# Block 0's experts of a two-block diffusion model: tokens as the stationary operand, context in four column groups

## The chip, the cores and the metric

One core of one Trainium2 chip. The metric is the device time of one execution of the whole program, in microseconds (us). Engines are called as in the profile: PE (TensorE, with PEld for its weight loads), DVE (VectorE), ACT (ScalarE), POOL (GpSimd), SP (SyncE, which issues most DMAs).

## The reference

Two blocks work on 1024 latent tokens and 256 context tokens of width 1024, all float32. Each block has a mixer (block 0: windowed means, block 1: a gated linear recurrence) and then an expert-choice feed-forward. The part that matters here, for block 0 with both streams:

```
cap = 2 * n // 16                      # 128 latent slots, 32 context slots
aff = softmax(h @ w_router)
gates, idx = top_k(swap(aff), cap)     # every expert picks its tokens
xs = h[idx]
y  = (silu(xs @ w_gate) * (xs @ w_up)) @ w_down * gates
out = zeros.at[idx].add(y)             # x = x + g2 * out
```

There are 16 experts a block, with w_gate, w_up and w_down of 1024 x 1024 each, 12.6 MB an expert. Block 0 does this for latent and context tokens with the same weights, block 1 for latent tokens alone. The shifts, scales and gates (g2 among them) come from a conditioning vector times `mod_w`, whose columns the kernel calls strips.

## The kernel before

**Precision.** Products of float32 numbers are made of float32r matmuls: each operand is split into hi (a copy as float32r, by ACT) and lo (the rest, by DVE), and hi*hi, hi*lo and lo*hi are summed. Weights come in chunks of 1 MB (128 partitions x 2048), twelve an expert, into a ring of four `raw` buffers; hi and lo go to six places, `w_hi` and `w_lo`, four chunks ahead of PE (`LEAD`). DVE's subtraction frees the raw buffer.

**Block 0** (`experts_stage`, L801). Gate and up: the weights are the stationary operand (128 x 128) and 160 tokens (128 latent, 32 context) move: one pass of w_hi over 320 columns (x_hi and x_lo side by side), one of w_lo over 160 (L938). Each of the eight column blocks j is added up (ACT L1010, DVE L1086), passed through silu and product, and split for the down product. Down: hidden tokens are the stationary operand and 512 columns of weights move, three matmuls for latent (L956) and two for context (L963). The tokens are gathered from DRAM by POOL, the results scattered back with addition.

**Block 1** (`experts_by_rows`, L1135). Tokens are the stationary operand in all three products. A chunk holds two rows of k of one matrix, and `products` makes twelve matmuls of 512 columns of it (L1251). Gate, up and hidden stand token by token, so tokens and hidden have to be turned by PE transposes (L1230, L1239), in two groups of four, into the two PSUM banks `turned`; ACT and DVE copy and split each group. The down product of expert e-1 follows the gate and up products of expert e. Six raw buffers (`RowRing`, L1107), freed by DVE's subtraction. The order of each engine's work is written out by hand in steps t = 0 to 11 of a round.

**Strips** (`Strips`, L224). Each strip is two chunks of `mod_w`. Its product (L271) is a plain float32 matmul with two stationary columns and 512 moving ones, in four column groups: group q writes PSUM partitions 32q and on. `norm_stage` (L403) of block 1, which follows block 0's experts, does one such product a tile beside its own work; its SP issues x first, then all strips. ACT copies a strip out ahead of the squares of a later tile.

## Time and profile before

| | us |
|---|---|
| median of 3 runs (lowest, highest) | 2341.27 (2335.73, 2342.16) |
| profiled execution | 2337.58 |
| its span | 2335.9 |
| PE busy in the span | 2044.5 (88%) |
| DVE busy | 1683.3 (72%) |
| ACT busy | 1260.2 (54%) |
| POOL busy | 300.9 (13%) |
| block 0's experts, PE at work | 253.7 to 1102.7 |
| block 1's experts, PE at work | 1740 to 2300 |

The mean granted clock of PE was 0.927 over the span. Busy time counts an engine's own instructions, so a busy PE is not PE at its peak; the stretches between the two expert stages are norms, the recurrence and the choice of tokens.

### The profile page before, as it was taken

To read this page: it belongs to the slowest core of one execution; us is meant where nothing else is said; L and a number is where in the kernel's file an instruction comes from. 1 tells how busy PE (TensorE), PEld (TensorE's weight loads), DVE (VectorE), ACT (ScalarE), POOL (GpSimd) and SP (SyncE) were. 2 spreads that over 40 slices of the span, in tenths; PEclk is the share of its full clock that TensorE was granted. 3 is DMA by queue.
4 is the path that set the end of the run, shared out by engine and by line. 5 is a ranking of instruction groups with operands and counts; after the bars stand their busy time and mean duration, and the time that the engine had idled before them with its cause. 6 is when DMAs were issued, how large, how long until landed. Compare 5 with 4: busy or idle time off the path is not lost. (4 is left out here: it accounts for less than half of the span.)

```text
span 2335.9 us, 31007 instructions
## 1 busy us (share of the span) xinstructions
PE 2044.5 (88%) x11380; PEld 1696.4 (73%) x11380; DVE 1683.3 (72%) x1980; ACT 1260.2 (54%) x1277; POOL 300.9 (13%) x130
## 2 busy tenths in 40 slices
PE   7876799999999999998459999649749999999993
PEld 4653788889999988887237777538528888888882
DVE  1467687878888888776246778642698999999993
ACT  4231555555555555553346776720337777777772
POOL 0000122222222222221000011000000111111110
PEclk9888899999999999999559999869869999999996
DMA  8529788787888888773741122030569999999995
GB/s 310 176 109 339 245 263 265 249 263 246 268 267 272 268 264 264 257 257 102 277 120 34 35 63 77 27 153 1 190 250 376 395 392 396 400 391 389 407 350 162
DMA packets 253109, 558.77 MB, mean 239 GB/s; under 512 B 12064, under 2 KB 164856, under 8 KB 228472
## 3 DMA queue, kind: packets, MB, share of 16 engines
q1 hardware_dynamic: 241143, 516.00, 61.2%
q0 software_dynamic: 11904, 41.95, 6.9%
q8 instruction: 39, 0.64, 0.1%
q14 instruction: 23, 0.18, 0.0%
HBM read 511.78 MB, written 46.14 MB: 239 GB/s over the span
## 5 line engine op out<-in xcount | busy, mean ns | idle before, releaser
L938 PE MATMUL moe_gu<-moe_x,moe_w_hi 128*128 128x320 f32 x2048 | 526.9, 343 | 0.9 <-DVE moe_x L1036 0.9
L1029 DVE TENSOR_TENSOR moe_w_lo<-raw,moe_w_hi 128x2048 fp32r<-128x2048 f32 x192 | 437.8, 2288 | 66.7 <-ACT moe_w_hi L983 66.7
L938 PE MATMUL moe_gu<-moe_x,moe_w_lo 128*128 128x160 f32 x2048 | 452.4, 241 | 0.0
L938 PEld LDWEIGHTS moe_gu<-moe_x,moe_w_lo 128*128 128x128 f32 x2048 | 380.0, 191 | 0.6
L938 PEld LDWEIGHTS moe_gu<-moe_x,moe_w_hi 128*128 128x128 f32 x2048 | 368.5, 189 | 2.5 <-DVE moe_x L1036 1.1
L983 ACT ACTIVATE moe_w_hi<-raw 128x2048 fp32r<-128x2048 f32 x192 | 364.7, 1909 | 1.5 <-PEq L105 1.5
L1325 DVE TENSOR_TENSOR moe_w_lo<-raw,moe_w_hi 128x2048 fp32r<-128x2048 f32 x128 | 289.6, 2287 | 18.7 <-ACT moe_w_hi L1285 18.5
L1285 ACT ACTIVATE moe_w_hi<-raw 128x2048 fp32r<-128x2048 f32 x128 | 245.4, 1918 | 66.9 <-PE moe_up_sum L1251 23.8
L956 PE MATMUL moe_y_sum<-moe_w_hi,moe_h 128*128 128x512 f32 x512 | 201.5, 394 | 0.0
L900 POOL DMA_INDIRECT x_lat<-moe_y,index_t x16 | 89.1, 5571 | 664.8 <-DVE moe_y_ctx L1070 664.8
L1325 DVE TENSOR_TENSOR moe_w_lo<-row_raw,moe_w_hi 128x2048 fp32r<-128x2048 f32 x64 | 146.4, 2291 | 27.2 <-ACT moe_w_hi L1285 27.2
L1010 ACT ACTIVATE moe_part<-moe_gu 128x320 f32<-128x320 f32 x128 | 56.2, 439 | 192.5 <-PE moe_gu L938 192.5
L1285 ACT ACTIVATE moe_w_hi<-row_raw 128x2048 fp32r<-128x2048 f32 x64 | 122.6, 1916 | 29.5 <-PE moe_y_sum L1251 17.2
L956 PEld LDWEIGHTS moe_y_sum<-moe_w_hi,moe_h 128*128 128x128 f32 x512 | 96.2, 188 | 39.0
L1251 PE MATMUL moe_y_sum<-moe_w_hi,moe_h_hi 128*128 128x512 f32 x256 | 101.8, 398 | 2.9 <-issue 2.9
L1251 PE MATMUL moe_gate_sum<-moe_w_hi,moe_x_hi 128*128 128x512 f32 x256 | 102.0, 399 | 1.9 <-DVE moe_x_lo L1332 1.9
L963 PE MATMUL moe_y_ctx_sum<-moe_w_lo,moe_h 128*32 128x512 f32 x256 | 101.0, 395 | 0.0
L1251 PE MATMUL moe_gate_sum<-moe_w_hi,moe_x_lo 128*128 128x512 f32 x256 | 100.5, 392 | 0.0
L963 PE MATMUL moe_y_ctx_sum<-moe_w_hi,moe_h 128*64 128x512 f32 x256 | 100.4, 392 | 0.0
L1251 PE MATMUL moe_gate_sum<-moe_w_lo,moe_x_hi 128*128 128x512 f32 x256 | 100.4, 392 | 0.0
L1251 PE MATMUL moe_y_sum<-moe_w_hi,moe_h_lo 128*128 128x512 f32 x256 | 100.3, 392 | 0.0
L1251 PE MATMUL moe_y_sum<-moe_w_lo,moe_h_hi 128*128 128x512 f32 x256 | 100.1, 391 | 0.0
(279 smaller groups left out, 4038.7 us busy)
## 6 DMA issues: line engine op xcount, KB each, us to landing
raw<-in_moe_w_up SPq DMA_DIRECT2D x126, 1024.0 KB, 7.4
raw<-in_moe_w_gate SPq DMA_DIRECT2D x98, 1024.0 KB, 7.0
raw<-in_moe_w_down SPq DMA_DIRECT2D x96, 1024.0 KB, 6.8
raw<-in_mod_w SPq DMA_DIRECT2D x48, 1024.0 KB, 7.6
row_raw<-in_moe_w_down SPq DMA_DIRECT2D x32, 1024.0 KB, 7.0
row_raw<-in_moe_w_gate SPq DMA_DIRECT2D x30, 1024.0 KB, 7.9
raw<-in_lru_w_in SPq DMA_DIRECT2D x8, 1024.0 KB, 7.2
x<-in_x SPq DMA_DIRECT2D x4, 1024.0 KB, 10.1
```

Of the source, the lines that this page charges most:

```text
L900: nc.gpsimd.indirect_dma_start(to, bass.IndirectOffsetOnAxis(ap=index, axis=0), add[:], None, compute_op=ALU.add).then_inc(added_s, 16)
L938: last = nc.tensor.matmul(out[:, 0:cols * slots], w[at][:, col:col + P], x[:, k, 0:cols, :], start=k == 0 and n == 0, stop=k == KC - 1 and ...
L956: last = nc.tensor.matmul(y_sum[c][:], a, b, start=k == 0 and n == 0, stop=k == KC - 1 and n == 2)
L963: last = nc.tensor.matmul(y_ctx_sum[0:rows * SLOTS_CTX, BANK * c:BANK * (c + 1)], a, b, start=k == 0 and n == 0, stop=k == KC - 1 and n == 1)
L983: nc.scalar.activation(w_hi[s % PLACES][:], core.raw[(first + s) % RING][:], ACT.Copy).then_inc(hi_done, 1)
L1010: nc.scalar.activation(part[j % 2][:], gu_view(j, 1), ACT.Copy).then_inc(part_done, 1)
L1029: nc.vector.tensor_tensor(w_lo[s % PLACES][:], core.raw[(first + s) % RING][:], w_hi[s % PLACES][:].bitcast(F32), ALU.subtract).then_inc(c ...
L1251: last = nc.tensor.matmul(sums[:, n, :], a[:, k, :], w[:, cols], start=k == 0 and m == 0, stop=k == KC - 1 and m == 2)
L1285: nc.scalar.activation(w_hi[place][:], ring.raw[(static(e, t) + LEAD) % ring.PLACES][:], ACT.Copy)\
L1325: nc.vector.tensor_tensor(w_lo[place][:], ring.raw[(static(e, t) + LEAD) % ring.PLACES][:], w_hi[place][:].bitcast(F32), ALU.subtract).the ...
```

## The change

Block 0's experts now run through `experts_by_rows` as well; `experts_stage` and its loader are gone. With `context` given, the function does the following.

- Latent tokens: as in block 1, twelve float32r matmuls of 512 columns a chunk.
- Context tokens: not split. Their 32 slots are the stationary operand, the raw float32 chunk moves, and the 1024 output columns are cut into four quarters, one for each column group of the array, so that `sum_ctx` holds [4 x 32, 256] in one bank. They are gathered and scattered as 128 rows of 256 numbers (index 4 * token + quarter, which the choice stage prepares).
- The raw buffers are freed by PE (`used`), not by DVE, since PE reads them; block 0 now has six of them, as block 1 has. The split runs three steps ahead (`LEAD` 3); block 1 keeps four.
- `turned` is one bank: two groups of latent transposes and one of context go through it one after another, for tokens and for hidden.
- When PE has used chunk 190 of 192, SP issues the first two strips of block 1's norm; `norm_stage` then issues strips from the third on.
- In both blocks chunk rows are now `(k p)` instead of `(p k)`: two pieces of 4 KB a partition instead of one of 8 KB, and the transposes read 128 neighbouring columns instead of every eighth. The turns of tokens and hidden are spread over several steps in both blocks.

The diff, cut to its core:

```diff
-        return w.rearrange("e (k p) f -> p e k f", p=P)[:, ds(e, 1), :, 256 * (s // 2):256 * (s // 2) + 256]
...
 def norm_stage(...):
                 if beside:
-                    for j in range(beside.count):
+                    for j in range(2, beside.count):
                         beside.load(sp, j)
...
 def choice_stage(...):
-                    nc.vector.tensor_copy(core.index_t[:, 32:48], lists[:, 1, 32:48]).then_inc(placed, 1)
+                    nc.vector.tensor_scalar(core.index_t[:, 32:48], lists[:, 1, 32:48], 1.0 * GROUPS, quarter[:], ALU.mult,
+                                            ALU.add).then_inc(placed, 1)
...
-                if ring:
-                    chunk_done(core, sp, core.chunks - 1)
-                    for s in range(ring.PLACES):
-                        ring.load(sp, block, s, s)
-                else:
-                    for s in range(RING):
-                        load_expert_chunk(core, sp, block, core.chunks, s)
+                chunk_done(core, sp, beside.first + 2 * beside.count - 1)
+                for s in range(min(8, ring.PLACES)):
+                    ring.load(sp, block, s, s)
...
 def row_chunk(io, block, s, e):
-    return w.rearrange("e (p k) f -> p e k f", p=P)[:, ds(e, 1), 2 * (s % 4):2 * (s % 4) + 2, :]
+    return w.rearrange("e (k p) f -> p e k f", p=P)[:, ds(e, 1), 2 * (s % 4):2 * (s % 4) + 2, :]
...
 def experts_by_rows(core, name, block, ring, g2_rows, x_lat, context=None, following=None):
-    PLACES, LEAD = 6, 4
+    PLACES, LEAD = (6, 3) if context else (6, 4)
+    QUARTER = D // GROUPS
+    TURNS = 3 if context else 2
...
+        freed = used if context else lo_done
         def bank(g):
-            return turned[:, g, :].rearrange("p (k m) -> p k m", k=4)
+            return turned[:, 0 if context else g, :].rearrange("p (k m) -> p k m", k=4)
...
+                if following:
+                    sp.wait_ge(freed, EXPERTS * EXP_CHUNKS - ring.PLACES + RING)
+                    for j in range(2):
+                        following.load(sp, j)
...
+                def products_ctx(e, t, tokens, c):
+                    w = ring.raw[static(e, t) % ring.PLACES]
+                    for kk in range(2):
+                        k = 2 * c + kk
+                        for q in range(GROUPS):
+                            first = D * kk + QUARTER * q
+                            last = nc.tensor.matmul(sum_ctx[GROUP_ROWS * q:GROUP_ROWS * (q + 1), 0, 0:QUARTER],
+                                                    tokens[:, k % 2, k // 2, :], w[:, first:first + QUARTER], start=k == 0,
+                                                    stop=k == KC - 1)
                     last.then_inc(used, 1)
...
                     for t in range(4):
                         products(e, t, x_hi, x_lo, gate_sum, t)
+                        if context:
+                            if t == 0 and more:
+                                wait(pe, y_ctx_ready, e - 1)
+                            products_ctx(e, t, x_ctx_t, t)
+                            if t == 0 and more:
+                                turn_hidden(e - 1, 2)
                     wait(pe, h_made, e * 2)
                     for t in range(4, 8):
                         products(e, t, x_hi, x_lo, up_sum, t - 4)
-                    last_round = isinstance(e, int) and e == LAST
-                    if not last_round:
-                        turn_tokens(e + 1)
-                    if len(steps) > 8:
-                        pe.wait_ge(h_ready, e * 2)
+                        if context:
+                            if t == 4:
+                                pe.wait_ge(silu_ctx_done, e + 1)
+                            products_ctx(e, t, x_ctx_t, t - 4)
+                        if t >= 6 and not last_round:
+                            turn_tokens(e + 1, t - 6)
+                    if more:
+                        pe.wait_ge(h_ready, e * TURNS)
                         wait(pe, y_ready, e * 2 - 2)
                         for t in range(8, EXP_CHUNKS):
                             products(e, t, h_hi, h_lo, y_sum, t - 8)
-                    turn_hidden(e, e if last_round else e + 1)
+                            if context:
+                                if t == 8:
+                                    pe.wait_ge(h_ctx_made, e + 1)
+                                products_ctx(e, t, h_ctx_t, t - 8)
+                                if t == 8 and not last_round:
+                                    turn_tokens(e + 1, 2)
+                            if t >= 10:
+                                turn_hidden(e, t - 10, e if last_round else e + 1)
...
     # with context, turn_tokens and turn_hidden of group g wait until group g - 1 is copied out of the bank
...
                     for t in steps:                      # ACT; DVE's lo copies follow in the same steps
-                        if t == 1 and (not isinstance(e, int) or e > 0):
-                            hidden_hi(e - 1)
+                        if t < TURNS and not first_round:
+                            hidden_hi(e - 1, t)
                         if t == 5:
                             gate(e)
-                        if t == 9 and not (isinstance(e, int) and e == LAST):
-                            tokens_hi(e + 1)
+                        if 8 <= t < 8 + TURNS and not last_round:
+                            tokens_hi(e + 1, t - 8)
                         weights_hi(e, t)
```

## Rows read from the trace of the kernel before

**Rows 1.** Windows: length, busy time of PE, PEld, DVE, ACT, POOL, PE clock, DMA share, GB/s.
```profile
253.70:1102.70 849.00, 848.97 (x5616) 757.41 (x5616) 675.47 (x964) 466.63 (x506) 175.18 (x60) 1.00 0.79 254
...
1800.00:2200.00 400.00, 400.00 (x1857) 334.05 (x1856) 368.51 (x232) 299.43 (x198) 54.18 (x23) 1.00 1.01 394
```

**Rows 2.** One line's instructions, block 0's latent results: durations, first and last start.
```profile
L1060 DVE SCALAR_TENSOR_TENSOR moe_y<-moe_y_sum,gate_t,g x32: 741/747/752, 309.9 to 1103.4; 128x512 f32<-128x512 f32 x32
```

**Rows 3.** Block 1: silu's line; then the timeline of PE (start, duration, idle before).
```profile
L1301 ACT ACTIVATE moe_silu_g<-moe_gate_sum x16: 1027/1032/1032, 1753.7 to 2261.6; 128x1024 f32<-128x1024 f32 x16
...
1766.65 1.13 PE L1239 MATMUL moe_turned<-ident,moe_hidden 128*128 128x128 f32 x8 [1.78 <-DVE moe_x_lo L1332]
...
1801.24 1.04 PE L1239 MATMUL moe_turned<-ident,moe_hidden 128*128 128x128 f32 x8
1802.04 0.48 PE L1251 MATMUL moe_gate_sum<-moe_w_hi,moe_x_hi 128*128 128x512 f32 x1
1802.35 0.39 PE L1251 MATMUL moe_gate_sum<-moe_w_lo,moe_x_hi 128*128 128x512 f32 x1
```

**Rows 4.** Timeline of PE and PEld around two strips' products in column groups.
```profile
99.58 1.90 PE L271 MATMUL mod_rows<-raw,silu_c 128*2 128x512 f32 x16
101.41 3.72 PE L1600 MATMUL pool_y<-w_pool,pooled 128*128 128x256 f32 x16
104.97 0.95 PE L287 MATMUL mod_cols<-pick,mod_row 128*128 128x2 f32 x8
...
200.20 0.11 PEld L271 LDWEIGHTS mod_rows<-raw,silu_c 128*2 128x2 f32 x8
...
200.20 0.61 PE L271 MATMUL mod_rows<-raw,silu_c 128*2 128x512 f32 x4
```

**Rows 5.** Weight loads of two widths by line, durations in ns.
```profile
L956 PEld LDWEIGHTS moe_y_sum<-moe_w_hi,moe_h x512: 186/188/192, 289.2 to 1101.6; 128*128 128x128 f32 x171
...
L963 PEld LDWEIGHTS moe_y_ctx_sum<-moe_w_lo,moe_h x256: 107/108/108, 290.0 to 1101.8; 128*32 128x32 f32 x128
```

**Rows 6.** Groups by line: splits and copies of block 1 (busy, mean ns, idle before).
```profile
L1325 DVE TENSOR_TENSOR moe_w_lo<-raw,moe_w_hi 128x2048 fp32r<-128x2048 f32 x128 | 289.6, 2287 | 18.7 <-ACT moe_w_hi L1285 18.5
L1285 ACT ACTIVATE moe_w_hi<-raw 128x2048 fp32r<-128x2048 f32 x128 | 245.4, 1918 | 66.9 <-PE moe_up_sum L1251 23.8 <-PE moe_gate_sum L1251 19.3 <-PEq L105 12.6
...
L1338 DVE TENSOR_TENSOR moe_h_lo<-moe_turned,moe_h_hi 128x512 fp32r<-128x512 f32 x32 | 20.5, 682 | 2.2 <-ACT moe_h_hi L1296 2.2
...
L1296 ACT ACTIVATE moe_h_hi<-moe_turned 128x512 fp32r<-128x512 f32 x32 | 17.4, 596 | 21.3 <-PE moe_turned L1239 21.3
```

**Rows 7.** Timeline of PE at the start of block 0's experts.
```profile
248.00 1.12 PE L915 MATMUL moe_gu<-ident,moe_xg 128*128 128x128 f32 x4 [8.28 <-DMA moe_xg<-h_lat,index_t]
...
253.67 0.63 PE L938 MATMUL moe_gu<-moe_x,moe_w_hi 128*128 128x320 f32 x1 [0.93 <-DVE moe_x L1036]
```

**Rows 8.** Timeline of DVE, POOL and SP's queue at that stage's end.
```profile
1102.71 1.41 DVE L1060 SCALAR_TENSOR_TENSOR moe_y<-moe_y_sum,gate_t,g 128x512 f32<-128x512 f32 x2 [15.12 <-PE moe_y_ctx_sum L963]
...
1108.99 1.34 POOL L900 DMA_INDIRECT x_ctx<-moe_y_ctx,index_t  x1 [0.30 <-issue]
...
1119.62 0.89 SPq L472 DMA_DIRECT2D x1a<-x_lat  x2
```

**Rows 9.** Timeline of PE and ACT in the norm behind it.
```profile
1128.73 3.68 PE L628 MATMUL norm1a_turned<-ident,norm1a_h 128*128 128x128 f32 x16 [26.06 <-DVE norm1a_h L571]
1137.95 1.89 PE L271 MATMUL mod_rows<-raw,silu_c 128*2 128x512 f32 x8 [5.54 <-DMA raw<-in_mod_w]
...
1143.01 1.05 ACT L502 ACTIVATE norm1a_squares<-x1a 128x1024 f32<-128x1024 f32 x1
```

**Rows 10.** DMA: L136's landing, x_ctx's load (KB, us to landing), a window.
```profile
DMA to landing us min/median/max: 4.7/6.0/19.1
...
x1a<-x_ctx SPq DMA_DIRECT2D x1, 1024.0 KB, 14.6
...
1127.00:1130.00 3.00, 1.26 (x6) 1.27 (x7) 1.79 (x4) 2.13 (x6) 0.00 (x0) 0.50 1.02 418
```

More of the change, by code:

```diff
@@ L648, in _, with choice_stage @@
                                             core.ident[0:EXPERTS, 0:EXPERTS])
-def choice_stage(core, name, block, logits, streams, beside, early, g2, ring=None):
+def choice_stage(core, name, block, logits, streams, beside, early, ring, g2, g2_ctx=None):
     nc = core.nc
@@ L759, in _ @@
                     beside.copy_out(act, j)
-                for s in range(streams):
-                    act.wait_ge(spread_made, s + 1)
-                    nc.scalar.activation(g2[:, s, :], spread[:].rearrange("p n m -> p (n m)"), ACT.Copy).then_inc(row_made, 1)
+                act.wait_ge(spread_made, 1)
+                nc.scalar.activation(g2[:, 0, :], spread[:].rearrange("p n m -> p (n m)"), ACT.Copy).then_inc(row_made, 1)
+                if streams == 2:
+                    act.wait_ge(spread_made, 2)
+                    for q in range(GROUPS):
+                        rows, first = slice(GROUP_ROWS * q, GROUP_ROWS * (q + 1)), BANK // 2 * (q % 2)
+                        nc.scalar.activation(g2_ctx[rows, :], spread[rows, q // 2, first:first + BANK // 2], ACT.Copy)
             @blk.tensor
@@ L1112, in __init__ @@
-    def __init__(self, core, stack):
-        self.core = core
-        self.raw = core.raw + [stack.enter_context(core.nc.sbuf_tensor(f"row_raw{i}", [P, CHUNK], F32, side="right"))
+    def __init__(self, core, stack, block, places):
+        self.core, self.PLACES = core, places
+        self.raw = core.raw + [stack.enter_context(core.nc.sbuf_tensor(f"row{block}_raw{i}", [P, CHUNK], F32, side="right"))
                                for i in range(self.PLACES - RING)]
-        self.landed = [stack.enter_context(core.nc.semaphore(f"row_landed{i}")) for i in range(self.PLACES)]
-        self.freed = stack.enter_context(core.nc.semaphore("row_freed"))
@@ L1119, in load @@
-    def load(self, sp, block, at, s, e_of=0, e=0):
+        self.landed = [stack.enter_context(core.nc.semaphore(f"row{block}_landed{i}")) for i in range(self.PLACES)]
+    def load(self, sp, block, at, s, e_of=0, e=0, freed=None):
         if not (isinstance(e, int) and at < self.PLACES):
-            sp.wait_ge(self.freed, e * EXP_CHUNKS + (at - self.PLACES + 1))
+            sp.wait_ge(freed, e * EXP_CHUNKS + (at - self.PLACES + 1))
         place = at % self.PLACES
@@ L1220, in _ @@
                 pool.wait_ge(scattered, 16 * EXPERTS)
+                if context:
+                    pool.wait_ge(scattered_ctx, 16 * EXPERTS)
             @blk.tensor
             def _(pe):
[L1224 to L1231 removed]
@@ new lines, in turn_hidden @@
+                def turn_hidden(e, g, of_tokens=None):
+                    if not context:
+                        pe.wait_ge(x_ready, of_tokens * TURNS + (g + 1))
+                    elif g == 0:
+                        pe.wait_ge(x_ready, of_tokens * TURNS + TURNS)
+                    else:
+                        pe.wait_ge(h_ready, e * TURNS + g)
+                    if g == 0:
+                        pe.wait_ge(h_made, e * 2 + 2)
+                    if g == 2:
+                        pe.wait_ge(h_ctx_made, e + 1)
+                        for m in range(2):
+                            last = nc.tensor.transpose(turned[:, 0, P * m:P * m + P], hidden_ctx[:, P * m:P * m + P],
+                                                       core.ident[:])
+                    else:
@@ L1299, in gate @@
                     act.wait_ge(used, number(e, 3) + 1)
+                    if context:
+                        wait(act, h_ctx_made, e)
+                        nc.scalar.activation(silu_ctx[:], sum_ctx[:, 0, 0:QUARTER], ACT.Silu).then_inc(silu_ctx_done, 1)
                     wait(act, h_made, e * 2)
@@ L2061, in program @@
                            + [(x[:, spans[1], :], x_dram[1].rearrange(tokens, p=P))],
-                           beside=strips, prefetch=lambda sp: [load_lru_chunk(core, sp, core.chunks, 0, i) for i in range(RING)])
+                           beside=strips[3], prefetch=lambda sp: [load_lru_chunk(core, sp, core.chunks, 0, i) for i in range(RING)])
             lru_stage(core, t_hi, t_lo, core.decay)
@@ L2083, in tile_pairs, with feed_forward_choice @@
     return [(x[:, 0:2, :], src[:, 0:2, :]), (x[:, 2:T_LAT, :], src[:, 2:T_LAT, :])]
-def feed_forward_choice(core, block, streams, x, rows, g2, seed, beside, early, ring=None, rstd=None):
+def feed_forward_choice(core, block, streams, x, rows, seed, beside, early, ring, g2, g2_ctx=None, rstd=None):
     nc, io = core.nc, core.io
@@ L2094, in feed_forward_choice @@
                    prefetch=lambda sp: [beside.load(sp, j) for j in range(early)])
-        choice_stage(core, f"choice{block}", block, logits, streams, beside, early, g2, ring)
+        choice_stage(core, f"choice{block}", block, logits, streams, beside, early, ring, g2, g2_ctx)
 _INS = ("x", "ctx", "vecs", "mod_b", "band", "mod_w", "pool_w", "lru_w_in", "lru_wa", "lru_wx", "lru_w_out",
```

512 lines of the change are left out of this document (169 added, 343 removed).

## Prediction

> **What bounds the kernel now.** I read the windows view by stage first. In block 0's expert stage, 253.7 to 1102.7, PE is busy all 849.0 us at a granted clock of 1.00, with DVE at 675, ACT at 467 and a DMA share of 0.79; in block 1's, over 400 us, PE is again busy all the time and the DMA share is 1.01 [rows 1]. So PE's instruction stream sets the length of both, and a change of block 0's stream is worth what it takes off that stream. The chain of waits that ended last only holds the final norm; it says nothing about these stages. One expert of block 0 takes (1102.7 - 309.9) / 15 = 52.85 us, from the first results of the first expert to those of the last [rows 2].
>
> **The change, part by part.**
>
> *Latent rows.* The new stream multiplies them as block 1 does: twelve matmuls of 512 columns a chunk, twelve chunks an expert. Block 1's silu starts at 1753.7 in the first round and at 2261.6 in the last, 507.9 us and 176 chunks later (8 + 14 x 12) [rows 3]. In it lie 30 turns of eight transposes, 0.80 us each to the next matmul start, which itself takes 0.31 until the one behind it, 0.09 more than the others (2.72 / 12, below), so 0.89 [rows 3], and one stall of 1.8 [rows 3]. (507.9 - 26.7 - 1.8) / 176 = 2.72 us a chunk; 192 chunks make 522.2 us.
>
> *Context rows.* Each chunk gets eight plain float32 matmuls, 32 stationary columns and 256 moving ones, in four column groups. Nothing of this size is in the trace, but the modulation strips have the same pattern with 512 columns: 16 records start 1.83 us before the next matmul (99.58 to 101.41), four at a time side by side, as the four that start together at 200.20 show [rows 4]. A record is half a float32 product and streams its 512 columns twice, 0.43 at 2.4 GHz; four batches are 1.71, so getting into this form and out costs 0.12. With 256 columns a batch streams for 0.213, four make 0.85, with 0.12 that is 0.97 us a chunk, 186.2 us in all. Bounds: if nothing ran side by side it would be 16 records at the 0.2225 of the 256-column float32 matmuls (101.41 to 104.97 for 16) [rows 4], 3.56 us; if entering were free, 0.85. I take 0.97, the row with the same form.
>
> The new stationary is 32 columns wide where the strips' is 2. A load of 128 columns is recorded at 188 ns, one of 32 at 108 [rows 5], so 0.83 ns a column, 27 ns for 32. Four fit into a batch of 213 ns if they run ahead of it. The row shows eight loads within 0.11 us, that is those of a second batch begun while the first streams [rows 4], so I count them at nothing. If they weren't hidden, 16 x 0.027 = 0.43 us a chunk, 82 us in all.
>
> The Trainium skill's page TensorEngine Tiling (Array Packing), section Tiling Modes (Key Properties), says that changing the tiling mode drains the TensorE; this kernel does so 192 times. The trace agrees that there is a price, and it is the 0.12 above, going in and out together, between float32 neighbours.
>
> *Transposes.* 20 an expert (8 + 2 for tokens, 8 + 2 for hidden), in groups of 4, 4 and 2. From 0.80 for eight plus about 0.09 for coming back, I take 0.5 for four and 0.3 for two: 2.6 us an expert, 41.6 us.
>
> *Start.* Tokens now turn through one PSUM bank, one group after another: from 248.00 [rows 7] 1.1 of transposes, 0.6 and 0.68 of copies [rows 6], the same again, then 0.5 and 0.4, with 0.1 at each of six hand-overs: 254.8, against 253.67 now [rows 7]. The first expert pays 3.4 us more than the others (309.9 - 253.67 - 52.85) because PE comes out of idling at the lower clock; that stays. Behind the first eight chunks nothing lies between the turns, so each waits for ACT, DVE and the product: 0.5 + 0.6 + 0.4 for the tokens' end, up to 1.4 for the product, 1.5 for the first hidden group, some 5.0 us (block 1 with two banks: 1.8 [rows 3]). At the end two hidden turns follow each other: 3.0.
>
> *Split three steps ahead, raw freed by PE.* When PE is through with chunk n-6, the load of n goes out, lands 6.0 us later (median now) [rows 10], and is split in 1.9 + 2.3 us [rows 6]: 10.2. PE reaches chunk n five chunks of 3.7 later, 18.5. A load may take 14 us before it stalls PE, so nothing is counted for it. What is tight is the small copy between two turns: it can queue behind one split (4.2 + 0.6 + 0.68, against one chunk of 3.7), 0 to 1.8 us in two places of each expert, 0 to 57 us. The split is usually over by then, as landing at 6.0 puts it ahead of PE's chunk end; I take 0.4 an expert, 6.0. Queued behind such a copy are the next weights, which have two chunks of slack. DVE has 12 x 2.29 plus copies, products and results (about 6.5) an expert, 34 of 47 us, ACT about 27.5 of 47 [rows 6], so neither becomes the bound. DMA moves the same bytes in 47 us instead of block 1's 34.7.
>
> Sum: 522.2 + 186.2 + 41.6 + 3.4 + 5.0 + 3.0 + 6.0 = 767.4 us from 254.8, so PE ends at 1022.2 instead of 1102.7: **-80.5 us**.
>
> *Tail of the stage.* Now the second scatter, the context's, is issued at 1108.99, 6.3 us after PE's end at 1102.7, and the next stage's loads go at 1119.62 [rows 8]. After: 0.4 and 1.5 us of results, the context scatter first, the latent one about 2.6 after PE's end. That is -3.7 if the last issue decides, and less if the latent scatter, four times the rows then, lands later than the context's: between 0 and -3.7, I take **-3.0**. The strips' four loads go out two chunks before the end, when no expert's load is left, and lie beside this.
>
> *First strips early.* In the next norm, PE is done with two tiles at 1132.4 and waits until 1137.95 for a strip, the strip's product takes 3.6 us, and ACT squares tile 2 only behind its copy, at 1143.01 [rows 9]. With the strip there, the product starts at 1132.4 and ACT at 1136.7: **-6.3 us**. The cover behind it is thin: x itself lands at 1120.55 + 14.6 = 1135.2 [rows 10]. Below: -1, if x comes later behind the strips' bytes; they have landed by then.
>
> *Block 1* runs through the same function: its weights come in two 4 KB pieces a partition instead of one of 8 KB. Loads of 4 KB rows ran at 418 GB/s with a share of 1.02 [rows 10], block 1 at 394 with 1.01 [rows 1], so I count nothing; but as its share is at 1.01, a rate lower by 1% would be 5 us. Its turns are split into four groups an expert, two more returns to the f32r matmuls of 0.09 each: **+2.5 us** (0 to 5). The extra list copies and memsets of the choice are under 1 us and lie in DVE's chain; they go into the range.
>
> Total: -80.5 - 3.0 - 6.3 + 2.5 = -87.3. The profiled execution took 2337.6 (span 2335.9 and 1.7 around it), 3.7 below the median of the runs, 2341.3. 2337.6 - 87.3 = 2250.3; I say 2251.
>
> **Rivals.**
> A. *The small copies queue behind the splits* in every expert: 57 instead of 6 us, 2302. For it: one bank, and three steps ahead instead of four. Against: the slack computed above, and in block 1 ACT waits for PE all the time, not PE for ACT [rows 1, 6].
> B. *Everything hidden*: no price for changing form (-23), no late copies (-6): 2222. Against it is the 0.12 of the strips.
> C. *Loads of the column groups are not hidden.* 82 us more, 2333: the gain is gone but for a few us. The page TensorE: Matmul & The Clock Gate of the Trainium skill, section The mechanism, says that a weight load overlaps matmuls in flight only when its row group differs; all four column groups here use all rows. Its figure in section LDWEIGHTS, columns / 1.2 ns, gives the same 27 ns. Against: the eight early loads in the strips, and the 128-column float32 loads of 188 ns that stay hidden under matmuls 0.2225 apart [rows 4, 5].
> D. *The column groups run side by side only two at a time* with 32-wide operands: a chunk's context costs 8 x 0.213 + 0.12 = 1.83 us, +165: 2416, slower than before. It becomes slower from 0.97 + 87 / 192 = 1.42 us a chunk on. For it: no row has 32-wide float32 stationaries. Against: batches of four in all strips. One at a time would be 3.56 us, 2748.
>
> **How the numbers follow.** Forecast 0.68, A 0.13, B 0.09, C 0.05, D 0.05. The range of 8 in 10 takes in B and A with the tail above it: 2220 to 2312 (the forecast's own: 2230 to 2285, from the late copies, the round without cover and block 1's DMA). No change is within 0.3%, 7 us, about what a measurement of this kernel can tell. Faster: forecast, A, B and half of C, 0.92; same: half of C, 0.03; slower: D, 0.05.
>
> **What would show it.** The results of the block 0 stage 47.3 us apart, 12 x 3.69 + 2.6 + 0.4 (first to last about 710 us instead of 793). Column-group matmuls of 256 columns in batches 0.21 apart, and 0.97 us between the last f32r matmul of a chunk and what follows; 1.4 would be C, 1.8 D. PE waiting for token or hidden copies more than 0.4 us an expert would be A. PE's first strip product of the norm directly behind the second tile's transposes. Block 1's silu 33.9 us apart, as now; more means that 4 KB pieces cost. What would make the prediction wrong most is the form of the context matmuls, as each 0.1 us there is 19 us.

## The result, and the profile after

The changed kernel takes 2300.96 us (median of 4 runs, 2298.14 to 2302.0) where the kernel before took 2338.5 beside it: a ratio of 0.9837, 95% interval 0.9816 to 0.9857. It is faster by 37.5 us (1.6%), where 87 were forecast. 2251 was too low by 50 us; the time is inside the range of 2220 to 2312. The profiled execution took 2301.7 with a span of 2299.6, 36.3 less than the span before.

Where the span went, in stretches that both traces have (us; "forecast" is the prediction's term):

| stretch | before | after | moved | forecast |
|---|---|---|---|---|
| to the first product of block 0's experts | 253.67 | 252.95 | -0.7 | +1.1 |
| from there to PE's end in that stage | 849.0 | 815.7 | -33.3 | -81.6 |
| to the next stage's first load | 16.9 | 15.5 | -1.5 | -3.0 |
| from there to the first LRU product | 98.1 | 87.2 | -10.9 | -6.3 |
| LRU to block 1's first silu | 536.0 | 542.7 | +6.7 | 0 |
| silu to silu, block 1 | 507.9 | 511.4 | +3.5 | +2.5 |

Behind the last silu both take 74.3. Windows of the kernel after (columns as in [rows 1]):

```profile
252.90:1068.60 815.70, 801.11 (x5686) 532.54 (x5686) 520.44 (x345) 427.71 (x316) 105.76 (x60) 0.99 0.82 266
300.00:900.00 600.00, 594.37 (x4271) 395.69 (x4269) 393.22 (x263) 323.90 (x240) 83.14 (x47) 1.00 0.85 277
```

PE is still the engine that is busy nearly all the time, at a granted clock of 1.00 (2.4 GHz) from 300 to 900. So the stage is long because PE's stream is. One chunk and the beginning of the next, PE's timeline (start, duration) and PEld's:

```profile
502.07 0.39 PE L1005 MATMUL moe_gate_sum<-moe_w_hi,moe_x_lo 128*128 128x512 f32 x1
502.38 1.07 PE L1017 MATMUL moe_sum_ctx<-raw,moe_x_ctx_t 128*32 128x256 f32 x16
503.39 0.50 PE L1005 MATMUL moe_gate_sum<-moe_w_hi,moe_x_hi 128*128 128x512 f32 x1
503.73 0.40 PE L1005 MATMUL moe_gate_sum<-moe_w_lo,moe_x_hi 128*128 128x512 f32 x1
503.97 0.40 PE L1005 MATMUL moe_gate_sum<-moe_w_hi,moe_x_lo 128*128 128x512 f32 x1
...
506.37 0.85 PE L1017 MATMUL moe_sum_ctx<-row_raw,moe_x_ctx_t 128*32 128x256 f32 x12
...
502.38 0.59 PEld L1017 LDWEIGHTS moe_sum_ctx<-raw,moe_x_ctx_t 128*32 128x32 f32 x16 [0.35 <-issue]
503.38 0.19 PEld L1005 LDWEIGHTS moe_gate_sum<-moe_w_hi,moe_x_hi 128*128 128x128 f32 x1 [0.41 <-issue]
```

A visit is PE's stay in the column groups, here the 16 records of a chunk's context products. A chunk is 506.37 - 502.38 = 3.99 us, forecast 3.69. The latent products alone take the forecast 2.72 (experiment 1), so the context costs 1.27 and not 0.97. It is spread over both crossings: the last f32r matmul before the visit takes 0.31 to the next start instead of 0.227 (+0.09), the visit itself 1.01 instead of the 0.85 of streaming, the first f32r matmul behind it 0.34 instead of 0.227 (+0.11), and the ten behind that 0.06 more together. PEld shows why it isn't hidden: the weight loader stands idle for 0.35 us ahead of the visit's first load, which begins only with the visit's first matmul (502.38), and again 0.41 ahead of the first 128-column load behind it. In the f32r stream each load begins with the matmul before its own.

Small copies do not hold up PE as rival A has it. The waits of 300 to 1040 (total, times, longest):

```profile
PE moe_sum_ctx L1017 <- DVE moe_y_ctx L1168: 6.2, 8, 1.1
...
ACT moe_w_hi L1081 <- DMA raw<-in_moe_w_up: 110.8, 43, 5.3
ACT moe_w_hi L1081 <- DMA row_raw<-in_moe_w_gate: 60.6, 27, 2.9
```

PE's one wait of note is 6.2 us for the context's results of the expert before, which must have left the bank. That ACT waits for landings is new; PE has the slack for it.

In the norm, the first strip's product is directly behind the second tile's transposes, where before PE was idle for 5.54 us [rows 9]:

```profile
1093.02 3.67 PE L611 MATMUL norm1a_turned<-ident,norm1a_h 128*128 128x128 f32 x16 [24.40 <-DVE norm1a_h L554]
1096.63 2.02 PE L253 MATMUL mod_rows<-raw,silu_c 128*2 128x512 f32 x16
```

### The profile page after: what moved, and what is told of

It is laid out like the page before. It is cut to its first block and busy times, and to the rows that moved or that the text cites. A ratio compares the mean times of both kernels' runs of the same rounds, so it can differ in the third digit from the quotient of the medians.

```text
span 2299.6 us, 29771 instructions
## 1 busy us (share of the span) xinstructions
PE 2002.2 (87%) x11444; PEld 1471.5 (64%) x11444; DVE 1522.7 (66%) x1362; ACT 1219.0 (53%) x1088; POOL 242.8 (11%) x130
## 5 line engine op out<-in xcount | busy, mean ns | idle before, releaser
L1134 DVE TENSOR_TENSOR moe_w_lo<-raw,moe_w_hi 128x2048 fp32r<-128x2048 f32 x256 | 582.0, 2287 | 195.2 <-ACT moe_w_hi L1081 195.0
L1081 ACT ACTIVATE moe_w_hi<-raw 128x2048 fp32r<-128x2048 f32 x256 | 489.6, 1914 | 204.4 <-DMA raw<-in_moe_w_up 116.7
L1134 DVE TENSOR_TENSOR moe_w_lo<-row_raw,moe_w_hi 128x2048 fp32r<-128x2048 f32 x128 | 291.6, 2289 | 127.4 <-ACT moe_w_hi L1081 125.7
L1081 ACT ACTIVATE moe_w_hi<-row_raw 128x2048 fp32r<-128x2048 f32 x128 | 245.0, 1916 | 117.1 <-DMA row_raw<-in_moe_w_gate 63.4
L1005 PE MATMUL moe_y_sum<-moe_w_hi,moe_h_hi 128*128 128x512 f32 x512 | 211.1, 412 | 3.9 <-issue 2.8
L1005 PE MATMUL moe_gate_sum<-moe_w_hi,moe_x_hi 128*128 128x512 f32 x512 | 212.0, 414 | 2.2 <-DVE moe_x_lo L1140 1.7
L1005 PE MATMUL moe_up_sum<-moe_w_hi,moe_x_hi 128*128 128x512 f32 x512 | 208.6, 407 | 0.0
L1005 PE MATMUL moe_gate_sum<-moe_w_lo,moe_x_hi 128*128 128x512 f32 x512 | 203.3, 397 | 0.0
L1005 PE MATMUL moe_up_sum<-moe_w_lo,moe_x_hi 128*128 128x512 f32 x512 | 200.7, 392 | 0.0
L1005 PE MATMUL moe_up_sum<-moe_w_hi,moe_x_lo 128*128 128x512 f32 x512 | 199.8, 390 | 0.0
L1005 PEld LDWEIGHTS moe_y_sum<-moe_w_hi,moe_h_hi 128*128 128x128 f32 x512 | 97.1, 190 | 29.9 <-issue 12.5
```

What stands on the lines that cost most here:

```text
L1005: last = nc.tensor.matmul(sums[:, n, :], a[:, k, :], w[:, cols], start=k == 0 and m == 0, stop=k == KC - 1 and m == 2)
L1081: nc.scalar.activation(w_hi[place][:], ring.raw[(static(e, t) + LEAD) % ring.PLACES][:], ACT.Copy)\
L1134: nc.vector.tensor_tensor(w_lo[place][:], ring.raw[(static(e, t) + LEAD) % ring.PLACES][:], w_hi[place][:].bitcast(F32), ALU.subtract).the ...
```

## The experiments

The question was where 51 us of the forecast gain went, above all the 46.4 by which PE ends later than forecast (1068.6 against 1022.2). The theory came to be that a visit of the column groups between 128-wide f32r matmuls has a fixed price, whatever is in it. The rivals: the products or the narrow weight loads themselves are dear; or the ring of six places and its landings set a floor. "Stage" below is the time from the first product of block 0's experts to the last, 815.7 in the kernel after.

**1. Fewer visits, work left out.** The context's products are done in one chunk of each four (the others of them are left out, so three quarters of that work are missing, and PE's last latent matmul frees those chunks).

```diff
+                    if c > 0:
+                        return
-                                                    stop=k == KC - 1)
+                                                    stop=kk == 1)
```

> Left out: the context products of three chunks in four (48 visits to the column groups stay of 192); PE's last latent matmul then frees the chunk. In the changed kernel a chunk without a transpose takes 3.99 us of PE (502.38 to 506.37), where 2.72 + 0.97 = 3.69 was forecast. Theory V (the miss is the price of a visit, 1.27 instead of 0.97): chunks without context fall to 2.72-2.75, those with it stay at 3.99, and the whole is 144 x 1.27 = 183 us shorter, about 2118. Rival W (a visit costs 0.97 and the rest are waits for weights, which the new ring of buffers freed by PE brings): chunks without context stay above 2.9, and the whole falls by under 145 us, to 2155 or more. If DMA becomes the bound at the shorter chunk, ACT's waits for landings grow and PE waits for DVE's lo parts.

Measured: 2217.26 us (one run), a stage of 734.5. A chunk without a visit is as forecast (its f32r matmuls start 0.227 apart, eight of them from 506.18 to 507.99: 2.72 for twelve), but the stage got shorter by 81 us and not by 183. What gave it back is in the waits of 300 to 900:

```profile
PE moe_turned L972 <- DVE moe_x_lo L1142: 34.4, 13, 3.3
PE moe_turned L992 <- DVE moe_h_lo L1147: 13.4, 13, 1.3
PE moe_sum_ctx L1019 <- DVE moe_y_ctx L1170: 12.1, 13, 1.5
```

PE now stands for the small copies, 2.6 us each for the tokens' ones. So rival A's mechanism exists; at 3.99 us a chunk its cover holds, at 2.72 it doesn't. The run can't price a visit, since the waits hide it.

**2. Narrow stationaries.** The same visits with 2 stationary columns a group, not 32 (30 of 32 context rows are left out).

```diff
-  sum_ctx[GROUP_ROWS * q:GROUP_ROWS * (q + 1), 0, 0:QUARTER], tokens[:, k % 2, k // 2, :]
+  sum_ctx[GROUP_ROWS * q:GROUP_ROWS * q + 2, 0, 0:QUARTER], tokens[:, k % 2, k // 2, 0:2]
```

> Changed in the computation: only 2 of the 32 context slots are multiplied, so the stationaries of the column groups are 2 columns wide as those of the strips, with the same 256 moving columns (and one memset of the sum bank at the start). Theory L (loads of 32 columns are exposed, four of 27 ns in each batch): the 16 records take 0.43 us less, 1.00 falls to below 0.65 or to the 0.85 of pure streaming. Theory F (only the first batch's four loads are exposed, as nothing can be loaded ahead while the array changes its form): 1.00 falls by about 0.1 to 0.90, 192 x 0.1 = 19 us in all. Theory S (the switch itself costs, whatever the width): 1.00 to 0.97 or no change, under 6 us.

Measured: 2299.01 us (one run), a stage of 809.6. A visit starts at 503.90 and the next at 507.82: 3.92 us a chunk, 0.07 less, between theory F (0.1) and theory S (at most 0.03). The width of the loads is not the cost; rival C is out.

```profile
503.90 1.04 PE L1017 MATMUL moe_sum_ctx<-raw,moe_x_ctx_t 128*2 128x256 f32 x16
507.82 0.40 PE L1017 MATMUL moe_sum_ctx<-row_raw,moe_x_ctx_t 128*2 128x256 f32 x4
```

**3. The same streaming without column groups.** Two plain float32 matmuls, 128 stationary columns and 256 moving ones, stand for the eight (its output is another product, and only one group of columns is read).

```diff
-   for q in range(GROUPS):
-       ... sum_ctx[GROUP_ROWS * q:GROUP_ROWS * (q + 1), ...], tokens[:, k % 2, k // 2, :], w[:, first:first + QUARTER]
+   nc.tensor.matmul(sum_ctx[:, 0, 0:QUARTER], tokens[:, k % 2, :, :] (as 128 columns), w[:, D * kk:D * kk + QUARTER])
```

> Changed in the computation: the context product of a chunk is two plain float32 matmuls with 128 stationary and 256 moving columns (4 records, each streaming its 256 columns twice, 0.85 us in all as in the column groups), so PE never changes its tiling. Theory P (the 0.42 us that a visit costs above 0.85 come from going between float32r and float32): the chunk stays near 3.9. Theory T (they come from changing the tiling): it falls to 2.72 + 0.89 = 3.6, 75 us less in all. If both have a share: the first f32r matmul behind it shows 0.31-0.34 to the next one either way, and what disappears is what the tiling costs.

Measured: 2251.06 us (one run), a stage of 770.7, 45 less than after.

```profile
503.61 0.39 PE L1005 MATMUL moe_up_sum<-moe_w_hi,moe_x_lo 128*128 128x512 f32 x1
503.84 1.02 PE L1015 MATMUL moe_sum_ctx<-raw,moe_x_ctx_t 128*128 128x256 f32 x4
504.51 0.58 PE L1005 MATMUL moe_up_sum<-moe_w_hi,moe_x_hi 128*128 128x512 f32 x1
504.93 0.40 PE L1005 MATMUL moe_up_sum<-moe_w_lo,moe_x_hi 128*128 128x512 f32 x1
...
507.47 0.81 PE L1015 MATMUL moe_sum_ctx<-raw,moe_x_ctx_t 128*128 128x256 f32 x3
...
503.61 0.85 PEld L1015 LDWEIGHTS moe_sum_ctx<-raw,moe_x_ctx_t 128*128 128x128 f32 x4
```

A chunk is 3.63, 0.91 above 2.72. Four float32 records at 0.216, the spacing of plain ones of this size in the kernel before (96.03 to 99.27 in the section on the steps), are 0.86. So going from f32r to float32 and back costs 0.05. The loads begin at 503.61 here, one matmul ahead of the visit. So the 0.36 us a chunk that the kernel after has on top, and its idle loader, come with the column groups. Of 192 x 0.36 = 69 us the stage shows 45, as PE now waits 9.8 us for the context's results and 4.5 for its silu between 300 and 900 (5.6 and nothing in the kernel after), and four transposes behind a visit add 0.44 us here where they add 0.34 there.

**4. Pairs.** The context's products of two chunks stand behind the second one, 96 visits, all else as after.

```diff
-                        if context:
+                        if context and t % 2:
...
-                            products_ctx(e, t, x_ctx_t, t)
+                            products_ctx(e, t - 1, x_ctx_t, t - 1)
+                            products_ctx(e, t, x_ctx_t, t)
```

> The context products of two chunks are done together, after the second chunk's latent products, everywhere: 96 visits instead of 192, the same matmuls. Raw buffers are freed two at a time. If a visit has a fixed price of 0.42 us above its 0.85 of streaming (entry 0.09, first batch and exit 0.15, first f32r matmul 0.11, slower next ones 0.05), 96 x 0.42 = 40 us go if all of it is fixed, 96 x 0.35 = 34 if the 0.05 and a part of the 0.15 belong to the matmuls: 2261 to 2267 against 2301 of the changed kernel. If the price is per matmul (exposed loads), nothing goes. Against it works the ring: a chunk is freed up to one chunk later, so a landing of 7.5 plus 4.2 of splitting has 14.7 us instead of 18.5; if that is too little, PE waits for lo parts and gives some back.

Measured: 2297.26 us (ratio to before 0.9832, 0.9796 to 0.9868), a stage of 812.4: hardly better than after. The PE stream did get shorter, but PE was busy for only 571.79 of 600 us, where the kernel after has 594.37. PE itself stood for the small copies. ACT, ahead of them, waited for the context's transposes, which stand a chunk later here, and for landings (waits of 300 to 900):

```profile
PE moe_turned L972 <- DVE moe_x_lo L1143: 14.1, 12, 1.5
PE moe_turned L992 <- DVE moe_h_lo L1148: 13.7, 12, 1.9
ACT moe_w_hi L1084 <- DMA raw<-in_moe_w_up: 82.2, 36, 4.6
ACT moe_h_ctx_t L1097 <- PE moe_turned L988: 44.9, 12, 6.2
ACT moe_x_ctx_t L1090 <- PE moe_turned L969: 39.8, 12, 3.7
```

Either could have made the copies late and eaten the gain; experiments 5 to 7 tell them apart.

**5. Fours, with a ring that can hold them.** The context's products of four chunks stand together, 48 visits. The latents' last product of a chunk releases its split weights through its own semaphore, and only the chunk place waits for the context; twelve chunk places and three of split weights (as much SBUF), split two ahead. The context's transposes stay where they were.

```diff
-    PLACES, LEAD = (6, 3) if context else (6, 4)
+    PLACES, LEAD = (3, 2) if context else (6, 4)
+    # ring.raw: six more places, 12 in all
...
-                    if not context:
-                        last.then_inc(used, 1)
+                    last.then_inc(lat_used, 1)
...
+                def products_ctxs(e, t, tokens, c):
+                    if c % OF == OF - 1:
+                        for i in range(OF - 1, -1, -1):
+                            products_ctx(e, t - i, tokens, c - i)
```

> Context products of four chunks together (48 visits of the column groups instead of 192); the latents' products release the split weights through a semaphore of their own, twelve chunk places and three places of split weights instead of six and six (as much SBUF), split two steps ahead, and the context's turned tokens stay early. Theory S (every visit of the column groups costs a fixed 0.40 us beside 0.87 us of streaming; TensorE alone sets the stage, and the pairs lost their gain only to waits that the pairs themselves made, since the places were freed in twos and the context's transposes came one chunk later): the stage is shorter by 144 x 0.40 = 58 us than the kernel after, 2243 us in all, moe_w_hi waits little for landings. Rival W (landings and the splitting of the weights set a floor of about 3.85 us a chunk once TensorE is quicker): 2295 us or more, with TensorE waiting for moe_w_lo or the ACT queue for landings. Rival L (with three places and a lead of two the splits come late after every small copy): TensorE idle at the chunks behind a turn, up to 1 us each, 2280 us or more.

Measured: 2243.36 us (2241.8 to 2243.51, ratio to before 0.9596, 0.9566 to 0.9625), a stage of 755.2. PE is busy all of 600 us and waits for nobody there:

```profile
300.00:900.00 600.00, 600.00 (x4618) 448.21 (x4618) 432.24 (x286) 349.45 (x259) 66.17 (x52) 1.00 0.81 296
...
505.72 3.66 PE L1023 MATMUL moe_sum_ctx<-raw,moe_x_ctx_t 128*32 128x256 f32 x64
509.31 0.66 PE L979 MATMUL moe_turned<-ident,moe_xg 128*128 128x128 f32 x4
...
954.06 3.66 PE L1023 MATMUL moe_sum_ctx<-moe_more_raw,moe_x_ctx_t 128*32 128x256 f32 x64
968.76 0.62 PE L1023 MATMUL moe_sum_ctx<-raw,moe_x_ctx_t 128*32 128x256 f32 x5
```

A visit of 64 records lasts 3.59 us, 0.90 a chunk. Where no transposes lie between two visits, four chunks take 968.76 - 954.06 = 14.70 us, where four with a visit each take 15.96 in the kernel after. 48 times these 1.26 are 60 us, and the stage is 60.5 shorter. This version beats both kernels, by 95 and by 58 us. Rivals W (a floor of landings and splits) and L (splits too late) are out for it: the DMA moved 296 GB/s over the same 600 us, more than the 277 of the kernel after, and neither PE nor ACT waited for a landing or a split.

**6. Pairs in this ring; 7. pairs in the old ring, with the latents' semaphore and early transposes; 8. one visit a chunk in this ring.**

```diff
-                OF = 4
+                OF = 2                                        # 6 and 7
+                OF = 1                                        # 8
...
+    PLACES, LEAD = (6, 3) if context else (6, 4)              # 7, with six chunk places
```

> The same places and semaphores as the kernel of fours, with the context products of two chunks together (96 visits). Theory S: 96 x 0.40 = 38 us less than the kernel after, 2262 us, 19 us above the fours. Rival W: the same time as the fours, about 2295 us. Rival L: 2280 us or more in both.

> Pairs again, with the places of the kernel after (six chunk places, six of split weights, three ahead), but the split weights are released by the latents' last product and the context's transposes stand one chunk earlier than in the first pairs, where ACT waited 3.5 us twice an expert for them. If these late transposes had eaten the gain of the first pairs, 2262 us as for theory S; if the six chunk places, freed in twos, had eaten it (landings late), 2290 us or more, with ACT still waiting for landings of moe chunks.

> The context's products chunk by chunk as in the kernel after, with the places and semaphores of the kernel of fours (twelve chunk places, three of split weights). Theory S: the places alone are worth only what TensorE waited in the kernel after, 5 to 10 us: 2293 us. Rival R (the places brought most of what fours and pairs won): 2275 us or less.

| visits | places chunk / split | us | stage | PE busy, 300 to 900 |
|---|---|---|---|---|
| 48 (fours) | 12 / 3 | 2243.36 | 755.2 | 600.00 |
| 96 (pairs) | 12 / 3 | 2269.41 | 783.2 | 598.93 |
| 96, early transposes | 6 / 6 | 2313.02 | 829.5 | 566.55 |
| 192 | 12 / 3 | 2331.13 | 845.2 | 579.05 |
| 192 (the kernel after) | 6 / 6 | 2300.96 | 815.7 | 594.37 |

The pairs in the new ring came 7 us above their expectation. Their stage is 28 us longer than that of the fours, where 19 were expected for 48 more visits. Visits make 18 of the 28: two pairs without transposes take 15.06 us, one four 14.70. Most of the rest lies at 28 places of the pairs, 0.2 to 0.3 us each, where the context's transposes come one chunk behind four latent ones. With the tokens' transposes, PE waits for DVE's small copy (567.96 + 0.68) and starts the context's 0.45 us after the last f32r matmul, where the fours have 0.23. With the hidden ones, the f32r product behind the four starts 0.74 us after them (0.41 in the fours), and the profile does not show for what it waits:

```profile
567.96 0.68 DVE L1157 TENSOR_TENSOR moe_x_lo<-moe_turned,moe_x_hi 128x512 fp32r<-128x512 f32 x1
568.69 0.44 PE L976 MATMUL moe_turned<-ident,moe_xg_ctx 128*128 128x128 f32 x2
...
389.30 0.66 PE L999 MATMUL moe_turned<-ident,moe_hidden 128*128 128x128 f32 x4
390.04 0.49 PE L1012 MATMUL moe_gate_sum<-moe_w_hi,moe_x_hi 128*128 128x512 f32 x1
```

The pairs in the old ring are worse than the first pairs, so not the late transposes but the six chunk places, freed in twos, ate the gain (from 400 to 900 ACT waited 109.0 us for the up chunks' landings, up to 9.2 each, and PE 26.3 for the small copies). And I was wrong on the last: with 192 visits the new ring loses 30 us where I had 8 to gain, and neither theory had that. A chunk without transposes takes the same 3.99 us in it (median of 131). The loss lies again at the 28 places of the context's transposes, which start 1.3 to 1.4 us after the last f32r matmul. Three places and a lead of two are too few there. Waits of 400 to 900, 192 visits:

```profile
PE moe_turned L995 <- DVE moe_h_lo L1162: 9.7, 10, 1.0
PE moe_turned L976 <- DVE moe_x_lo L1157: 8.4, 9, 0.9
...
ACT moe_w_hi L1093 <- PE moe_gate_sum L1012: 93.4, 40, 3.2
```

ACT may start a split only when PE is through with the chunk three before, and the small copy is queued behind that split: rival L, or A under another name. In the fours, 3.6 us of context after each fourth chunk may let ACT and DVE catch up; no run shows that alone. So the new ring alone brings no gain, and in one ring fewer visits mean a shorter stage: the number of visits brought the gain of the fours, with places to hold the chunks.

**9. Twice the visits.** The kernel after, with each chunk's latent products cut in halves and half of the context's products behind each: the same products, 384 visits.

```diff
+                            products_ctx(e, t, x_ctx_t, t, (0,))
+                            products(e, t, x_hi, x_lo, gate_sum, t, (1,))
+                            products_ctx(e, t, x_ctx_t, t, (1,))
```

> The kernel after, with each chunk's latent products cut in two halves and the context's eight column-group products of a half behind each: the same products and the same loads, 384 visits of the column groups instead of 192. Theory S (a visit costs 0.45 us whatever it holds, from 3.99 us a chunk alone, 7.53 us for a pair and 3.59 us of context in a four): plus 192 x 0.45 = 86 us, less some 8 us of waits that a slower TensorE covers: 2380 us. Rival P (the price goes with the products themselves, and the fours and pairs won by something else, as the places): 2300 us, no change.

Measured: 2366.42 us (ratio to before 1.0121, 1.0079 to 1.0163), a stage of 881.0. 65.3 us for 192 more visits is 0.34 each, and the timeline has a visit every 2.17 us, 4.34 a chunk, 0.35 more than 3.99:

```profile
502.43 0.64 PE L1017 MATMUL moe_sum_ctx<-row_raw,moe_h_ctx_t 128*32 128x256 f32 x8
503.00 0.50 PE L1005 MATMUL moe_y_sum<-moe_w_hi,moe_h_hi 128*128 128x512 f32 x1
503.34 0.40 PE L1005 MATMUL moe_y_sum<-moe_w_lo,moe_h_hi 128*128 128x512 f32 x1
...
504.60 0.64 PE L1017 MATMUL moe_sum_ctx<-row_raw,moe_h_ctx_t 128*32 128x256 f32 x8
```

The price is the visit's: rival P (no change) is out. Its size was 0.35 where I had put 0.45. PE waited for others only 6.5 us between 400 and 900.

**10. The norm's strips alone.** The kernel after without its early strips.

```diff
-        ..., (g2_ctx[:], core.x_ctx), strips[3])
+        ..., (g2_ctx[:], core.x_ctx))
-                for j in range(2, beside.count):
+                for j in range(beside.count):
```

> The kernel after without its edit on the strips: the norm stage loads all its strips itself, as before. Theory E (the early strips alone brought the norm stage's 10.9 us, which is more than the 6.3 us forecast since the later strips move up too and TensorE's clock is higher): from the end of block 0's experts to the first product of the LRU stage 98 us instead of 87.2, total 2312 us. Rival C (6.3 us are the strips', the rest is the clock of the run): 93.5 us, total 2307 us.

Measured: 2311.07 us. The first load of the norm is at 1085.79, the first LRU product at 1184.06: 98.3 us, as the 98.1 before.

```profile
1094.58 3.67 PE L611 MATMUL norm1a_turned<-ident,norm1a_h 128*128 128x128 f32 x16 [23.24 <-DVE norm1a_h L554]
1104.28 1.89 PE L253 MATMUL mod_rows<-raw,silu_c 128*2 128x512 f32 x8 [6.03 <-DMA raw<-in_mod_w]
```

The early strips are the whole of it. The ten other experiments, all with early strips, took 87.8 to 90.0 us there, the kernel after 87.2, so their worth is 8 to 11 us.

**11. Block 1's chunks in 8 KB pieces.**

```diff
-    return w.rearrange("e (k p) f -> p e k f", p=P)[...]
+    return w.rearrange("e (p k) f -> p e k f" if block else "e (k p) f -> p e k f", p=P)[...]
```

> The kernel after with block 1's chunks again in one 8 KB piece for each partition (two neighbouring rows), as before, and block 0's in two 4 KB pieces; block 1's turns stay spread over the steps. Forecast theory: block 1's experts take 3.5 us more than before since the turns of four are now alone between float32r products, each with its own change of form; the pieces cost nothing: 563 us from the first product to the last, 2301 us in all. Rival (the pieces make the landings later): 559.5 us, 2297.5 us in all.

Measured: 2300.14 us (ratio to before 0.9843, 0.9812 to 0.9875). First product to last in block 1: 561.9 us, beside 563.0 in the kernel after and 562.3 to 563.0 in the ten others, 559.4 before. From silu to silu it is 512.0, beside 511.4. If the pieces cost anything it is about 1 us. The rest is put down to the spread turns by difference; no run has those alone.

## Why the prediction was wrong, by its steps

- **PE's stream sets the stage** (read from the windows): right, before and after. Where PE's stream was made shorter without more room in the ring (1, 4, 7) it stopped being so.
- **Latent rows, 2.72 a chunk, 522.2**: right. A chunk without a visit in experiment 1 shows it, and so do the fours, with 2.73 for the twelve matmuls from 499.69 to 502.42.
- **Context rows, 0.97 a chunk, 186.2: this step failed.** Measured 1.27, 243.8 us in all, **57.6 more**. The batches run four at a time, 0.21 to 0.24 apart, as forecast. What was mis-sized is the 0.12 for "getting into this form and out": it is 0.42 (1.27 less 0.85). I read it from the strips' 16 records, first start to next start, 1.83 us, and that holds only what is lost between these two starts. PE was busy on both sides of that row, and its neighbours in the trace of before show the rest:

```profile
96.03 3.62 PE L1600 MATMUL pool_y<-w_pool,pooled 128*128 128x256 f32 x16
99.27 0.38 PE L1600 MATMUL pool_y<-w_pool,pooled 128*128 128x256 f32 x1
...
101.73 0.38 PE L1600 MATMUL pool_y<-w_pool,pooled 128*128 128x256 f32 x1
```

These matmuls start 0.216 apart (15 steps from 96.03 to 99.27). The last one ahead of the strip has 0.31 to the strip's start at 99.58 (+0.09), the first one behind it, at 101.41, has 0.32 (+0.10) [rows 4]. So the strip's crossing is 0.31 and not 0.12, which would have given 1.16 a chunk: some 37 of the 57.6 us could be read in the trace of before. (The 0.2225 a record of the prediction's bound holds that +0.10 too.) The other 0.1 shows only between f32r matmuls: 0.09 before the visit, 0.15 in it, 0.17 behind it, with the loader idle for 0.35 and 0.41. Above 2.72 of latents and 0.85 of streaming a chunk, a visit costs 0.39 with 8 records (experiment 9), 0.42 with 16, 0.39 with 32 (experiment 6: 7.53 us from 499.70 to 507.23) and 0.41 with 64 (experiment 5). Experiment 3, without column groups, leaves 0.06 of it. The prediction had called this form its weakest point, at 19 us for each 0.1, and then bounded it from below only (rival B) and by other mechanisms above (C, D); a dearer crossing was no rival of its own.
- The rule of the Trainium skill's page TensorEngine Tiling (Array Packing), section Tiling Modes (Key Properties), that a change of tiling mode drains TensorE, speaks for the idle loader on both sides, and the trace agrees: no load begins ahead of the crossing, while in experiment 3, without a change of mode, it does.
- **Loads of 32 columns at nothing**: right within 0.07 us a chunk (experiment 2); 16 loads take 0.59 us in all, inside 1.01 of streaming. By the Trainium skill's page TensorE: Matmul & The Clock Gate, section The mechanism, they would wait, as the four groups share their rows; the measurement, 0.59 us of loads inside 1.01, decides against that here, as rival C didn't come.
- **Transposes, 2.6 an expert, 41.6**: too dear. A chunk with four takes 4.33 (522.32 to 526.65), with two 4.13, against 3.99: 0.34 and 0.14, so 1.64 an expert, 26.2 us, **15 less**. The 0.5 for four is right where they stand between f32r matmuls (8.02 us in experiment 6 for two chunks with them, 7.53 without). Here they stand directly behind a visit, where the first f32r matmul would lose time anyway; in experiment 3, without column groups, the same four add 0.44.
- **Start, first expert, round 0, end, late copies: 17.4 together**: 815.7 less 522.2, 243.8 and 26.2 leaves 23.5, **6 more**. The 6.2 us of waits for the context's results are about that much, a wait that the prediction didn't name; the copies' 6.0 us weren't there. The stage began 1.9 earlier than forecast: the first transposes started at 246.74 instead of 248.00, and the prediction's own terms for the start add up to 254.3, not to its 254.8. So PE's end: 57.6 - 15.4 + 6.1 - 1.9 = 46.4 late.
- **Tail, -3.0**: measured -1.5, within its bounds. The latent scatter went 2.7 after PE's end, as forecast, but the next load follows it by 12.8 us (1071.31 to 1084.10), where before the context's was last and 10.6 ahead [rows 8]: so the latent scatter, which goes last and carries four times the bytes, seems to decide, the lesser case of the two named (it has as many rows as the context's, 128, not four times as many as the prediction says).
- **First strips, -6.3**: -10.9, 8 to 11 over the runs. The mechanism is right (experiment 10). The first strip's product comes 5.8 nearer to the stage's first load (12.5 instead of 18.3). What was left out is that the stretch from there to the first LRU product gets shorter too, 74.6 instead of 79.8: the later strips' loads go out earlier (at 1097.86), and the stage's granted clock was 0.62 where it was 0.52 before. No run tells these two apart.
- **Block 1, +2.5**: +3.5 in this trace, of which 0 to 1 is the pieces'. Within its bounds.
- **The LRU stage, not in the sum**: +6.7 from the first LRU product to block 1's first silu. Most of it isn't the change's: to block 1's first product the same code took 521.9 to 524.2 us in seven of the traces and 527.8 to 529.0 in five, the kernel after among them (522.3 before). The granted clock goes with it: between 105 and 157 us behind the first LRU product it is 0.92 to 0.95 in those five and 0.97 to 1.00 in all others. Over 100 us it is 0.95 in the kernel after, and 1.00 in experiment 11 with its 521.9:

```profile
1180.00:1280.00 100.00, 93.55 (x437) 77.63 (x436) 64.07 (x58) 65.79 (x71) 10.83 (x6) 0.95 0.14 40
```

```profile
1180.00:1280.00 100.00, 92.17 (x450) 76.75 (x449) 64.55 (x58) 66.16 (x72) 10.81 (x6) 1.00 0.14 40
```

- **The whole**: PE's end 46.4, tail 1.5, norm -4.6, LRU 6.7, block 1 1.0: 51.0 us less gain than forecast, which is 87.3 - 36.3.
- **Rivals**: A gave nearly the right time (2302) for a wrong reason: no copy held up PE between 300 and 1040 in the kernel after. It becomes true as soon as PE is quicker or the ring shorter (experiments 1, 4, 7 and 8). B, C and D are out.

## What to carry to other kernels

Going into column groups and back cost TensorE about 0.4 us between f32r matmuls, whatever the visit held; so count the visits, and gather their work (four chunks a visit, with places to hold them: 58 us off this kernel) before shortening what is inside. To gather, a buffer must live longer: give each reader its own release and put the places where the slowest reader is. And when a switching cost is read from a trace, take a row with busy neighbours on both sides and count what the neighbours lose too: between its own first start and the next start the strip showed 0.12 of its 0.31.

## What the runs showed of the hardware

- Changing the division of the array, 0.39 to 0.42 us a visit between f32r matmuls and 0.31 between float32 ones, is dearer than changing between float32 and f32r, which is 0.05 (experiment 3), and stationaries 2 or 32 columns wide make 0.07 of difference (experiment 2).
- No weight load ran ahead across such a change (the loader stands idle for 0.35 and 0.41 us); within the visit, 16 loads for four groups side by side take 0.59 us and are all but hidden.
- The LRU stage's granted clock is not the same in all executions of the same code (0.95 and 1.00 in one stretch), and its length differs by 6 us with it; in these runs a change of this size there says nothing of an edit.
